# Order of the softmax exponential and the copy of the transposed probabilities on ScalarE, in the attention of a two-block transformer

**Trace summary.** How to read it: one execution, slowest core, us unless ns; L and a number is a source line. 1 busy time by engine, 2 the same in 40 slices (tenths; PEclk the granted TensorE clock), 3 DMA queues, 4 the chain that set the end, 5 groups by cost and what they waited for, 6 DMA issues and landing times.

```text
span 3852.1 us, 47911 instructions
## 1 busy us (share of the span) xinstructions
PE 3562.1 (92%) x17280; PEld 2924.6 (76%) x17280; DVE 1878.6 (49%) x2754; ACT 1205.5 (31%) x1879; POOL 361.2 (9%) x408
## 2 busy tenths in 40 slices
PE   8937999999996899999999968999999998789998
PEld 4827878888864778888888837888888886478886
DVE  5475575544445644445434454544543453554343
ACT  3126331221222533333223246322232322553232
POOL 1002310000110220001000103100100010130001
PEclk9968999999998899999999979999999999799999
DMA  5300123343311013333333310333333333013332
GB/s 192 104 22 17 61 88 114 109 130 114 95 49 55 1 50 98 98 95 96 100 91 109 78 33 3 95 103 89 99 92 98 93 93 89 1 39 93 98 96 78
DMA packets 535083, 313.94 MB, mean 81 GB/s; under 512 B 14174, under 2 KB 507960, under 8 KB 534968
## 3 DMA queue, kind: packets, MB, share of 16 engines
q1 hardware_dynamic: 534968, 312.43, 27.2%
HBM read 310.30 MB, written 2.10 MB: 81 GB/s over the span
## 4 chain that ended last, share of the span: by engine, by line
PE 83%; DVE 8%; ACT 3%; issue 3%; POOL 1%; DMA 1%; SPq 1%; DVEq 0%; ACTq 0%; POOLq 0%
PE ps L726 24%; PE ps L727 24%; PE ps L728 24%; PE ps L1067 2%; PE ps L1046 1%; DVE nmax L1831 1%; DVE scr L1788 1%; ACT scr L1396 1%; POOL scr L1976 1%; PE ps L787 1%; PE ps L830 1%; DVE scr L1620 1%; DVE hl_lat L1612 1%; DMA w_raw<-in_w_out 1%; PE ps L1124 1%
## 5 line engine op out<-in xcount | busy, mean ns | idle before, releaser
L1472 DVE TENSOR_TENSOR w_lo_sb<-w_raw,w_hi_sb 128x1024 fp32r<-128x1024 f32 (+1 forms) x460 | 589.7, 1282 | 1371.6 <-ACT w_hi_sb L1160 1370.0
L1160 ACT ACTIVATE w_hi_sb<-w_raw 128x1024 fp32r<-128x1024 f32 (+1 forms) x460 | 508.1, 1105 | 1456.8 <-PE ps L728 1390.5
L726 PE MATMUL ps<-hh_lat,w_lo_sb 128*128 128x512 f32 x1952 | 771.1, 395 | 39.8 <-DVE hl_lat L1612 22.6
L727 PE MATMUL ps<-hl_lat,w_hi_sb 128*128 128x512 f32 x1952 | 763.6, 391 | 0.0
L728 PE MATMUL ps<-hh_lat,w_hi_sb 128*128 128x512 f32 x1952 | 762.9, 391 | 0.0
L726 PEld LDWEIGHTS ps<-hh_lat,w_lo_sb 128*128 128x128 f32 x1952 | 368.5, 189 | 133.5 <-issue 25.2
L728 PEld LDWEIGHTS ps<-hh_lat,w_hi_sb 128*128 128x128 f32 x1952 | 368.6, 189 | 77.7
L727 PEld LDWEIGHTS ps<-hl_lat,w_hi_sb 128*128 128x128 f32 x1952 | 369.0, 189 | 73.9 <-issue 1.0
L726 PE MATMUL ps<-h2h,w_lo_sb 128*128 128x512 f32 x704 | 275.2, 391 | 1.9 <-DVE z L1720 1.5
L727 PE MATMUL ps<-h2l,w_hi_sb 128*128 128x512 f32 x704 | 273.9, 389 | 0.0
L728 PE MATMUL ps<-h2h,w_hi_sb 128*128 128x512 f32 x704 | 273.9, 389 | 0.0
(11 more groups left out here) (277 smaller groups left out, 5444.2 us busy)
## 6 DMA issues: line engine op xcount, KB each, us to landing
w_raw<-in_ffn_w_gu SPq DMA_DIRECT2D x176, 512.0 KB, 3.8
w_raw<-in_w_ff SPq DMA_DIRECT2D x128, 512.0 KB, 4.0
w_raw<-in_ffn_w_down SPq DMA_DIRECT2D x64, 704.0 KB, 4.6
z<-in_w_mod SPq DMA_DIRECT2D x64, 512.0 KB, 5.1
w_raw<-in_w_in SPq DMA_DIRECT2D x56, 512.0 KB, 3.8
w_raw<-in_w_out SPq DMA_DIRECT2D x32, 512.0 KB, 3.9
scr<-in_w_mod SPq DMA_DIRECT2D x16, 512.0 KB, 5.1
scr<-in_w_mod SPq DMA_DIRECT2D x3, 2048.0 KB, 12.1
```

The source lines that it names most:

```text
L726: nc.tensor.matmul(dst, wl, hi[:, k, 0:n], start=(k == 0), stop=False)
L727: nc.tensor.matmul(dst, wh, lo[:, k, 0:n], start=False, stop=False)
L1160: nc.scalar.activation(w_hi_sb[:, slot, 0:kt * P], w_raw[:, slot, 0:kt * P], ACT.Copy).then_inc(S["w_hi"], 1)
L1472: nc.vector.tensor_tensor(w_lo_sb[:, slot, 0:kt * P], w_raw[:, slot, 0:kt * P], w_hi_sb[:, slot, 0:kt * P].bitcast(F32), ALU.subtract).the ...
```

**Timings so far.**

| | before |
|---|---|
| time, median of 3 (lowest to highest) | 3854.04 us (3853.63 to 3855.42) |
| the profiled execution's own time | 3854.04 us |
| its span | 3852.1 us |
| TensorE matmul busy | 3562.1 us, 92% |
| VectorE busy | 1878.6 us, 49% |
| ScalarE busy | 1205.5 us, 31% |
| GpSimd busy | 361.2 us, 9% |
| 360 to 390 us (latent attention, first block): TensorE / VectorE / ScalarE / GpSimd busy | 28.89 / 16.07 / 19.54 / 9.06 us, granted clock 1.00 |
| 2320 to 2350 us (attention, second block): the same | 23.80 / 14.94 / 20.08 / 10.46 us, granted clock 0.89 |

**Task.**

```python
def gqa_blocks(q, k, v):                       # first block: 8 heads, 768 keys (latent) or 256 (context)
    def one_block(qblk):                       # 128 queries
        s = jnp.einsum('bkgqd,bkmd->bkgqm', qblk, k).astype(jnp.float32)
        p = jax.nn.softmax(s, axis=-1).astype(v.dtype)
        return jnp.einsum('bkgqm,bkmd->bkgqd', p, v)
...
def causal_block_attention(q, k, v, scale, log_decay_cum=None):   # second block: 6 + 6 heads, 512 tokens
    def one_block(args):                       # 128 queries
        sc = jnp.einsum('bhqd,bhkd->bhqk', q_blk, k, preferred_element_type=jnp.float32) * scale
        if log_decay_cum is not None:
            sc = sc + c_blk[..., :, None] - log_decay_cum[..., None, :].astype(jnp.float32)
        sc = jnp.where(kpos[None, :] <= qpos[:, None], sc, -jnp.inf)
        p = jax.nn.softmax(sc, axis=-1).astype(v.dtype)
        return jnp.einsum('bhqk,bhkd->bhqd', p, v)
```

**Patch.** In the loop over steps of the attention stages on ScalarE, step u held the copy of the transposed probabilities of unit u - lag first, and then the exponential of unit u. The change puts the exponential first and the copy behind it. Take-outs and preparations stay behind both. Nothing is changed on another engine, and the waits of each instruction stay the same.

```diff
                         for u in range(U + lag(st) + 3):
-                            for i, (v, kts) in enumerate(groups):
-                                if v == u - lag(st) and on_act(st, i):
-                                    act.wait_ge(S["p_turned"], st.at("p_turned", i + 1))
-                                    if v >= 3:
-
-                                        act.wait_ge(S["pv_done"], st.at("pv_done", v - 2))
-                                    nc.scalar.activation(pt_dst(st, v, kts), pt_src(i, kts), ACT.Copy
-                                                         ).then_inc(S["pt_act"], 1)
                             if u < U:
                                 n = n_keys(st, unit(st, u)[1])
                                 act.wait_ge(S["s_max"], st.at("s_max", u + 1))
...
                                 nc.scalar.activation(att_p(st, u, n), s_slot(st, u, n), ACT.Exp, bias=nmax[:, i:i + 1],
                                                      accum_out=rsum[:, i:i + 1]).then_inc(S["p_exp"], 1)
+                            for i, (v, kts) in enumerate(groups):
+                                if v == u - lag(st) and on_act(st, i):
+                                    act.wait_ge(S["p_turned"], st.at("p_turned", i + 1))
+                                    if v >= 3:
+
+                                        act.wait_ge(S["pv_done"], st.at("pv_done", v - 2))
+                                    nc.scalar.activation(pt_dst(st, v, kts), pt_src(i, kts), ACT.Copy
+                                                         ).then_inc(S["pt_act"], 1)
```

**Predicted.** First block: TensorE bounds between head changes, a ScalarE, VectorE and GpSimd chain at them. Terms 4 + 20 + 14 = 38 us at most, taken as 32 for overlap with existing waits: 3886 us, range 3866 to 3902 us.

**After the run.** Run time went up by 0.81%.

| | before | after |
|---|---|---|
| time, median (lowest to highest) | 3854.73 us (3853.63 to 3857.43, 4 runs) | 3886.23 us (3884.61 to 3887.87, 4 runs) |
| ratio, 95% interval | | 1.0081 (1.0063 to 1.0098) |
| span of the profiled execution | 3852.1 us | 3883.5 us |
| TensorE matmul / VectorE / ScalarE / GpSimd busy | 3562.1 / 1878.6 / 1205.5 / 361.2 us | 3570.8 / 1879.1 / 1199.8 / 361.2 us |

The kernel became 31.5 us slower (3886.23 - 3854.73). No engine got work of note: TensorE's busy time rose by 8.7 us, the others' stayed. The rest is waiting.

The account below looks back on a forecast made before the run.

Parts of the forecast that it names:

- 20 us at the head changes of the first block: First-block head changes: late copy delays the next maximum and the transposes; 10 us a stage, 20 us for two.
- The head change with only a split of the next query: First block: copy ahead of the query split, then behind the exponential before the transposes; 1.0 us for each of 7 heads.
- A take-out with its split ahead of it: First-block head changes where a take-out with its split precedes, 3 a stage: another 0.9 us estimated.
- 4 us in the steady units: Steady units: copy would end near 364.57, transposes want its bank at 364.47; 0.1 us over some 40 units, 4 us.
- 14 us in the second block: Second-block head changes: copy follows the exponential, transposes needing its bank start 0.65 us later; 22 head changes, 14 us.
- No change in the context stage: Context stage, where the exponential waited behind a copy: put at no change.
- The strongest way to the other side: Most second-block and context units: scaling and transposes some 0.3 us sooner, head changes absorb late copy; about 3840 us; faster 0.06.

**Why the prediction was right.**

**The direction and the size.** I predicted 3886 us, between 3866 and 3902 us, because the copy, put behind the exponential, would hold the next transposes at head changes. The kernel took 3886.23 us against 3854.73 us. That the two figures are so close is partly chance, as the terms below show.

**The main cause.** A unit is 128 queries of one head. A head change is the few steps in which ScalarE splits the operands of the next head, and for each second head takes out a finished pair and splits it too. There it waits for a row maximum that comes late. The copy used to run in that wait; put behind the exponential, it keeps its PSUM bank, and TensorE, which needs the bank for the next transposes, waits. In the first block the copy besides stands ahead of the split of the next head's query and delays the next maximum. TensorE's wait for this copy went from nothing to 51.6 us in the trace, while its wait for GpSimd's scaling at the same instruction fell from 31.3 to 7.1 us. With the copy first again only in the steps with a split and in the step after each, the kernel took 3858.39 us, not told apart from the kernel before (ratio 0.9998 to 1.0017).

**"20 us at the head changes of the first block": the mechanism was right, the term too large.** With the copy first again in those steps TensorE's idle time fell by 7.0 us in each of the two latent stages, so by 14 us. The head change with only a split of the next query was forecast to cost 1.0 us and cost 0.86: the maximum behind the split came 3.76 us behind the one before it, where it had been 3.27, and the next one 5.53 instead of 5.16. A take-out with its split ahead of it was to add 0.9 us. Of two such head changes in turn one has it. A pair of heads takes 25.63 us between like maxima (372.15 to 397.78), where it took 23.33 (369.12 to 392.45): 2.30 us more, the growth of the units between included. Less the 0.86 of the plain head change that is 1.44 for the one with the take-out, 0.58 above the plain one. I had counted the copy at its record of 0.60 us for each time that it stands on the chain; it holds the chain for 0.49.

**The two halves of that cost are of like size.** With the copy first again only where the step ends with a split, TensorE's idle time fell by 3.7 us in each latent stage; only in the step after, by 4.6 and 4.5 us (two steps of a stage are both). I had expected the late split to be the larger half, and it was not.

**"4 us in the steady units": a little high.** A unit between head changes grew from 2.69 to 2.82 us where the copy reaches the next transposes. With the new order left in only those steps the latent stages kept 1.7 and 0.7 us of idle time, 2.4 us together.

**"14 us in the second block": 11.5 us by the length of its stages.** The forecast was 0.65 us for each of 22 head changes; the transposes there waited 1.63 us where they had waited 1.12, so 0.51 us. The copy first again in the step after the split alone brought these stages back to 94.5 and 93.9 us, from 100.6 and 98.6 (before: 94.5 and 93.2). That the bank is what the transposes wait for was tried by itself: with three banks in turn in the second block and the copy late as in the change, they no longer waited for it, and TensorE's idle time in the stages was 0.8 and 1.5 us above that of three banks with the early copy, where it had been 5.0 and 5.6 us above with two. The Trainium skill, page "Perfetto Trace Analysis", section "Optimizing Tensor Performance", lets independent matmul groups rotate through different PSUM banks so that emptying one overlaps with the next group's matmuls. The trace agrees, with the condition that it puts a number on: two banks were enough while the copy ran in the wait for the maximum, a third gained nothing then (3855.07 us against 3853.38, ratio 0.9993 to 1.0012), and with the copy late a third took away 0.51 us of waiting of the transposes at one head change, from 1.63 to 1.12 us.

**A third bank moved the wait and did not end it.** With three banks and the late copy the two stages of the second block were still 3.2 and 5.0 us longer than with three banks and the early copy. The products with the values read what the copy writes, and their weight loads now waited for it, 2.6 and 3.1 us in all, where they had not waited with the early copy. From the start of the transposes to the second of these products the 11 head changes of a stage took 3.3 and 4.0 us more. So in the second block the late copy costs by itself: with two banks the transposes wait for it, with three the products behind them.

**"No change in the context stage": it became shorter.** From its first row maximum to the first latent one the profiled execution took 36.4 us, where the kernel before took 37.8. The other kernels show the gain more clearly, at one and the same granted clock of 0.72: 36.4 us with the change and 35.9 with the copy first again only in the step after a split, against 39.1, 39.1 and 39.2 us in the three kernels whose context stage had the old order, or had it in the steps with a split. That is about 3 us for the new order in the steps with a split. Only 1.4 us show against the kernel before, which ran that stage at a clock of 0.77. TensorE's wait for the exponential, ahead of the scores that take over its bank, is part of it: 1.6 us in that stretch where the gain stands, 2.5 us where it does not. The rest has no cause shown.

**The strongest way to the other side came only there.** It was that exponentials ahead of late copies would start the scaling sooner in most units of the second block and of the context stage. With the new order kept in half of the second block's steps its stages took 92.9 us each, against 94.5 and 93.2 us: at most 1.9 us of gain in all, which the spread of the kernel before (3850.86 to 3859.73 us) would hide. The context stage did gain, as said above.

**The sum.** The terms were 4, 20 and 14 us, 38 in all, and 6 were taken off for overlap with waits that were there already. Measured were 18.0 us longer latent stages, 11.5 us in the second block, 1.4 us less in the context stage and 3.3 us elsewhere, together 31.4 us. So the 6 us stood in for terms that were each too large, and the context stage and the rest had no term. That the sum came out within 1 us of the forecast is luck; the direction and the main wait are not.

**What stays open.** The 3.3 us outside the attention stages have no cause shown. With the copy first again only at the splits, the last stage of the second block ran at a granted clock of 0.84 instead of 0.89 and was busy for 84.04 instead of 79.61 us; whether the order of the copy sets the stretches in which the clock is low was not tried. Transposes into the free part of the bank under copy were not tried as a way out either. The Trainium skill, page "PSUM — Partial Sum Buffer", section "PSUM bank collisions raise a hardware error", wants two engines kept apart by bank, not by address; no run here shows such a collision.

**What to carry to other kernels.**

On an engine that works in its own fixed order, put a short piece of work that frees a buffer for another engine ahead of an instruction that waits, if its own input is there already: it then runs in the wait at no cost. Look for this where the pipeline is disturbed, at a head change, and not in the steady units: there the same exchange cost 0.13 us a unit, at a head change 0.5 to 1.4 us each time. In the trace the sign is an idle time in front of the waiting instruction that is longer than the work put behind it (1.91 us of idle against 0.59 us of copy), and a consumer whose releaser has changed its name. One more buffer is no full substitute for the order: here the third bank freed the transposes, and the products that read the copy waited in their place.

**What the runs showed of the hardware.**

The record of a ScalarE instruction overlaps the next one's start: the copy of 128x512 has a record of 0.59 us, and the chain holds it for 0.49. The exponential with a row sum is followed by a second instruction, the read-out of the sum, of 0.19 to 0.23 us, at each of the 176 exponentials of the kernel before.

The matmuls of an attention stage of the second block (547 to 549 records) were busy for 79.3 to 84.0 us in the kernels with two banks, as the granted clock went from 0.89 to 0.84. A stage's length alone would have put that down to the order of the copy; its length less TensorE's busy time does not.

Matmul busy time can hide a wait as well. With three banks and the late copy it was 83.33 us at a clock of 0.87, more than the 81.91 us of the changed kernel at 0.85, because the products with the values waited for ScalarE's copy while the records of the transposes before them and of the first product covered most of the wait. At full clock that first product has a record of 0.38 us, the next ones 0.28. The waits of the weight loads (2.6 us in that stage) show it.
